# Activating the first MLP's hidden strips on ScalarE, beginning the second product sums early, and taking first-matrix pieces one at a time

## The edit

At the end of a strip VectorE forms T1 and the first part of T2 for the second piece pair ahead of the drain; the rest of T2 stays in the group. The drain becomes one 128x1024 addition in place of four 128x256 ones with bias. ScalarE does bias with relu (four 128x256 operations) and the square (one 128x1024), in the group after the split of its fourth middle piece. The strips of the first matrix that went by pairs (high, high, low, low, then the reverse) go by single pieces (high, low, then low, high). The high part of the last hidden strip's first half moves into the last pass of `mlp` on both engines.

```diff
             def up_strip(q, e, free):
-                strip(q, e, GB, xx, KT, nothing, free=free, by_pairs=True)
+                strip(q, e, GB, xx, KT, nothing, free=free)
...
+            def squared(i, k):
+
+                act.wait_ge(strip_out, outs(E_MLP + 2 * i + k + 1))
+                for j in range(SN):
+                    last = act.activation(hid[:, k, j, :], hid[:, k, j, :], ACT.Relu,
+                                          bias=prm[:, ds(COL["b1"] + 4 * k + j + 8 * i, 1)])
+                last.then_inc(hid_relu, 1)
+                act.wait_ge(hid_relu, 2 * i + k + 1)
+                act.activation(hid[:, k, :, :], hid[:, k, :, :], ACT.Square).then_inc(ff_made, 1)
+
+            def group_end(q, i, k, n):
 
                 split_group(n + 1, q + 1, 0)
                 t_high(n + 1, 1)
                 splits(q + 1, N8, (2, 3))
+                squared(i, k)
                 splits(q + 2)
...
-            def mixed_pieces(n, q, r0, buf):
+            def two_sums(n, q, r0, buf):
...
+                even, odd, made = w_raw[:, r0, 0:N8], w_raw[:, r0 + 1, 0:N8], t_raw[:, buf, :]
                 dve.wait_ge(raw_in[r0], 16 * q + 16)
                 dve.wait_ge(raw_in[r0 + 1], 16 * q + 16)
                 dve.tensor_tensor(odd[:, 0:512], even[:, 0:512], odd[:, 0:512], ALU.add).then_inc(t1_made, 1)
                 if not (isinstance(n, int) and n < 2):
                     dve.wait_ge(t_used, n - 1)
                 dve.wait_ge(t1_made, n + 1)
-                own.done(dve.tensor_tensor(made[:, 0:512], odd[:, 0:512], odd[:, 512:N8], ALU.subtract))
-                own.need()
+                return own.done(dve.tensor_tensor(made[:, 0:512], odd[:, 0:512], odd[:, 512:N8], ALU.subtract))
+
+            def two_more(r0, buf, second):
+
+                even, made = w_raw[:, r0, 0:N8], t_raw[:, buf, :]
+                own.need(second)
                 dve.tensor_tensor(made[:, 512:1536].rearrange("p (h c) -> p h c", h=2),
                                   even.rearrange("p (h c) -> p h c", h=2),
                                   made[:, 0:512].unsqueeze(1).to_broadcast([P, 2, 512]), ALU.subtract).then_inc(t_made, 1)
...
-            def activated(e, i, k, group):
+            def summed_strip(e, k, group):
 
                 dve.wait_ge(half_out, e + 1)
-                for j in range(SN):
-                    ins = dve.scalar_tensor_tensor(hid[:, k, j, :], group[:, j, 0:S],
-                                                   column("b1", 4 * k + j + 8 * i), half[:, j, :], ALU.add, ALU.add)
-                ins.then_inc(strip_out, 1)
-
-            def squared(e, k):
-                dve.wait_ge(strip_out, outs(e))
-                dve.scalar_tensor_tensor(hid[:, k, :, :], hid[:, k, :, :], 0.0, hid[:, k, :, :], ALU.max,
-                                         ALU.mult).then_inc(ff_made, 1)
+                dve.tensor_tensor(hid[:, k, :, :], group[:, :, 0:S], half[:, :, :], ALU.add).then_inc(strip_out, 1)
...
             def strip_end(q, i, k, n):
 
-                e = E_MLP + 2 * i + k
                 los(q + 2, N8, (0, 1))
-                mixed_pieces(n, q + 2, 2, 0)
+                two_more(2, 0, two_sums(n, q + 2, 2, 0))
                 lo(q + 2, 2)
-                activated(e, i, k, GB)
+                two_sums(n + 1, q + 3, 0, 1)
+                summed_strip(E_MLP + 2 * i + k, k, GB)
                 lo(q + 2, 3)
-                squared(e + 1, k)
                 t_low(n, 0)
 
             def group_end(q, pair, n, done):
 
-                mixed_pieces(n + 1, q + 1, 0, 1)
+                two_more(0, 1, None)
                 los(q + 1, N8, (0, 1))
```

More of the change, by code:

```diff
@@ L239, in build @@
         t1_made, t_made, t_hi, t_lo, t_used = (sem(n) for n in ("t1_made", "t_made", "t_hi", "t_lo", "t_used"))
-        s_made, s_hi, s_lo = sem("s_made"), sem("s_hi"), sem("s_lo")
+        hid_relu, s_made, s_hi, s_lo = sem("hid_relu"), sem("s_made"), sem("s_hi"), sem("s_lo")
         q_zero, q_out, q_kept = sem("q_zero"), sem("q_out"), sem("q_kept")
@@ L1292, in strip_end @@
                 t_high(n, 0)
-            def group_end(q, n):
+            def squared(i, k):
[7 more added lines that the diff above has]
+            def group_end(q, i, k, n):
                 split_group(n + 1, q + 1, 0)
@@ L1306, in next_inputs_of, with mlp @@
                 act.activation(s_hi_of, half[:, :, :], ACT.Copy).then_inc(s_hi, 1)
-            def mlp(i):
+            def mlp(i, between=None):
                 q, n = 8 * i + 80, 4 * i - 2
-                group_end(q, n)
+                group_end(q, i + 1, 0, n)
+                if between is not None:
+                    between()
                 splits(q + 3)
                 strip_end(q + 2, E_MLP + 2 * i + 3, 1, None, n + 2)
-                group_end(q + 4, n + 2)
+                group_end(q + 4, i + 1, 1, n + 2)
             splits(76)
@@ L1318, in _ @@
             splits(77)
+            squared(0, 0)
             splits(78)
             halves(E_MLP + 1, 4 * 76 + 8, GA)
+            squared(0, 1)
             next_inputs_of(0)
@@ L1335, in _ @@
             splits(82, N8, (2, 3))
+            squared(1, 0)
             splits(83)
             strip_end(82, E_MLP + 3, 1, None, 0)
-            group_end(84, 0)
+            group_end(84, 1, 1, 0)
             next_inputs_of(1)
@@ L1346, in _ @@
                 strip_end(8 * i + 94, E_MLP + 2 * i + 6, 0, i + 2, 4 * i + 6)
-            ff_high(ff_last, 7, 0)
-            mlp(6)
+            mlp(6, lambda: ff_high(ff_last, 7, 0))
             ff_high(ff_last, 7, 1)
@@ L1943, in add_sums @@
                 add_tokens(2 * pair + nn, sums_of(nn), None, None)
-            def mixed_pieces(n, q, r0, buf):
-                even, odd = w_raw[:, r0, 0:N8], w_raw[:, r0 + 1, 0:N8]
-                made = t_raw[:, buf, :]
+            def two_sums(n, q, r0, buf):
+                even, odd, made = w_raw[:, r0, 0:N8], w_raw[:, r0 + 1, 0:N8], t_raw[:, buf, :]
                 dve.wait_ge(raw_in[r0], 16 * q + 16)
@@ L2052, in _ @@
             los(76, N8, (0, 1, 2))
-            activated(E_MLP, 0, 0, GB)
+            summed_strip(E_MLP, 0, GB)
             lo(76, 3)
-            squared(E_MLP + 1, 0)
             los(77)
             los(78, N8, (0, 1, 2))
-            activated(E_MLP + 1, 0, 1, GA)
+            summed_strip(E_MLP + 1, 1, GA)
             lo(78, 3)
-            squared(E_MLP + 2, 1)
             next_inputs_of(0, 78)
             los(80, N8, (0, 1, 2))
-            activated(E_MLP + 2, 1, 0, GB)
+            summed_strip(E_MLP + 2, 0, GB)
             lo(80, 3)
-            squared(E_MLP + 3, 0)
             los(81)
@@ L2086, in _ @@
                 own.leave(5)
-            ff_low(ff_last, 7, 0)
             def first_pair():
+                ff_low(ff_last, 7, 0)
                 combined(0)
```

## The computation

```python
def first_block(...):
    ...
    ff = jnp.square(jax.nn.relu(jnp.einsum('bsd,df->bsf', h, mlp_w1) + mlp_b1))
    ff_out = jnp.einsum('bsf,fd->bsd', ff, mlp_w2) + mlp_b2
    h = layer_norm(ALPHA * h + ff_out, ln2_g, ln2_b)
    return h
```

## Where the time went without the edit

| what | kernel before |
|---|---|
| median of three runs | 2662.54 us |
| profiled execution, its own time | 2665.61 us |
| its span in the trace | 2663.8 us |
| TensorE matmul busy | 2625.3 us (99%) |
| VectorE busy | 1903.8 us (71%) |
| ScalarE busy | 1403.6 us (53%) |
| mean granted TensorE clock | 0.999 |
| HBM traffic over the span | 185 GB/s |

### One profiled run, no edit

One profiled execution on the slowest core, in us unless ns is written; L12 is line 12 of the kernel. 1 busy time (PEld: TensorE's weight loads), 2 busy tenths in 40 slices (PEclk: granted clock), 3 DMA queues, 4 the chain that ended last, 5 costly groups with the idle time before them and its releaser, 6 DMA issues.

```text
span 2663.8 us, 40298 instructions
## 1 busy us (share of the span) xinstructions
PE 2625.3 (99%) x14301; PEld 2262.6 (85%) x14301; DVE 1903.8 (71%) x2031; ACT 1403.6 (53%) x1621; POOL 39.8 (1%) x31
## 2 busy tenths in 40 slices
PE   9999999999999999999999999999999999999999
PEld 8888888888888888888888878878888888888888
DVE  7788876544454658778887987997666666666667
ACT  5767765444444545444444545587554444444444
POOL 0000000000000100000000001000000000000000
PEclk9999999999999999999999999999999999999999
DMA  7555555555655555556565564544555555555554
GB/s 262 183 182 189 189 188 192 199 181 189 202 198 198 172 178 174 191 178 204 173 195 183 189 197 155 171 142 132 177 190 189 189 189 189 189 188 189 189 189 168
DMA packets 133891, 494.15 MB, mean 186 GB/s; under 512 B 14864, under 2 KB 15376, under 8 KB 133776
## 3 DMA queue, kind: packets, MB, share of 16 engines
q1 hardware_dynamic: 133776, 492.62, 56.2%
HBM read 490.46 MB, written 2.10 MB: 185 GB/s over the span
## 4 chain that ended last, share of the span: by engine, by line
PE 85%; DVE 7%; ACT 3%; issue 3%; DMA 1%; DVEq 0%; SPq 0%; ACTq 0%
PE ps_b L464 22%; PE ps_a L464 14%; PE ps_b L475 11%; PE ps_a L475 7%; PE ps_a L574 4%; PE ps_a L575 4%; PE ps_a L573 4%; PE ps_b L573 4%; PE ps_b L575 4%; PE ps_b L574 4%; DVE w_lo L1552 2%; ACT w_hi L1017 1%; DMA w_raw<-w_dram 1%; DVE tlo L1576 1%; PE ps_b L954 1%
## 5 line engine op out<-in xcount | busy, mean ns | idle before, releaser
L1552 DVE TENSOR_TENSOR w_lo<-w_raw,w_hi 128x1024 fp32r<-128x1024 f32 (+1 forms) x908 | 1117.9, 1250 | 606.8 <-ACT w_hi L1017 597.8
L1017 ACT ACTIVATE w_hi<-w_raw 128x1024 fp32r<-128x1024 f32 (+1 forms) x908 | 966.7, 1075 | 1108.6 <-PE ps_b L464 210.2
L464 PE MATMUL ps_b<-xx,w_hi 128*128 128x512 f32 x1632 | 395.2, 393 | 5.7 <-DVE xx L1869 2.3
L464 PEld LDWEIGHTS ps_b<-xx,w_hi 128*128 128x128 f32 x1632 | 300.1, 189 | 68.7 <-issue 5.8
L475 PEld LDWEIGHTS ps_b<-xx,w_lo 128*128 128x128 f32 x1632 | 208.4, 192 | 6.9
L475 PE MATMUL ps_b<-xx,w_lo 128*128 128x256 f32 x1632 | 211.4, 283 | 0.0
L464 PE MATMUL ps_a<-x,w_hi 128*128 128x512 f32 x704 | 165.9, 390 | 0.0
L464 PE MATMUL ps_b<-x,w_hi 128*128 128x512 f32 x704 | 165.5, 390 | 0.0
L464 PE MATMUL ps_a<-xx,w_hi 128*128 128x512 f32 x672 | 163.7, 392 | 0.0
L464 PEld LDWEIGHTS ps_b<-x,w_hi 128*128 128x128 f32 x704 | 130.8, 188 | 26.2
L464 PEld LDWEIGHTS ps_a<-x,w_hi 128*128 128x128 f32 x704 | 130.7, 188 | 26.1
(11 more groups left out here) (367 smaller groups left out, 4159.0 us busy)
## 6 DMA issues: line engine op xcount, KB each, us to landing
w_raw<-w_dram SPq DMA_DIRECT2D x836, 512.0 KB, 3.3
w_raw<-w_dram SPq DMA_DIRECT2D x72, 640.0 KB, 4.0
zz<-x_dram SPq DMA_DIRECT2D x8, 256.0 KB, 5.0
x_res<-x_dram SPq DMA_DIRECT2D x4, 512.0 KB, 4.4
out_dram<-res SPq DMA_DIRECT2D x3, 512.0 KB, 2.8
out_dram<-res SPq DMA_DIRECT2D x4, 128.0 KB, 2.1
const<-const_dram SPq DMA_DIRECT2D x1, 449.0 KB, 6.2
prm<-prm_dram SPq DMA_DIRECT2D x1, 308.0 KB, 6.7
```

The source lines that it names most:

```text
L464: last = nc.tensor.matmul(group[:, j, :], w_hi[:, r, o * P:o * P + P], moving(src, at + k), start=begins and k == 0, stop=not begins and k ...
L1017: act.activation(w_hi[:, r, 0:width], w_raw[:, r, 0:width], ACT.Copy).then_inc(hi_done, 1)
L1552: dve.tensor_tensor(w_lo[:, r, 0:width], w_raw[:, r, 0:width], w_hi[:, r, 0:width].bitcast(F32), ALU.subtract).then_inc(lo_even if r % 2 = ...
```

## Expected

TensorE was taken to bound the kernel, losing one wait in each of 13 groups; removing wait and slow matmuls, 13 x (1.46 to 1.75) = 19 to 23 us, gave 2642 us, range 2637 to 2652.

## Timing with the edit

Change in run time: -1.1%.

The kernel after takes 2634.2 us (median of four runs, 2633.66 to 2634.88) against 2663.01 us for the kernel before in the same comparison: 28.8 us less, ratio 0.9893, 95% interval 0.9876 to 0.9910. The forecast had 2642 us and a range of 2637 to 2652 us.

The account below looks back on a forecast made before the run.

Parts of the forecast that it names:

- the 3.0 us taken from VectorE's list and the slack: Between drain and second pair's low part, VectorE sheds some 3.0 us, twice the wait; low part ready over 1 us early.
- ScalarE's load is harmless: ScalarE takes on about 2.6 us a strip where it idled 1.17 us; splits move some 1 us, covered by earlier group start.
- taking first-matrix pieces one at a time: First-matrix strips by single pieces ask for first low parts earlier but release ring slots earlier; nothing counted.
- the cost of a stop: At the second piece pair's first product, TensorE loses 1.46 us a group, 1.46 to 1.75 us with slow matmuls after it.
- the slow first matmuls after each stop: TensorE's first matmuls behind each group's stop run slow; removing this saves perhaps 0.1 to 0.3 us a group.
- The chain: VectorE's unbroken list from the strip's drain, 1188.08 to about 1197.3 us, delivers the second pair's low part late to TensorE.
- T1 and T2 fit into the idle time ahead of the drain: At a strip's end, T1 and T2 go into the 1.49 us in which VectorE idles ahead of the drain.
- its slower outcome: T1 and T2 await raw pieces, delaying drain; late splits: 2.2 us new waits in 13 groups, about 2671 us; slower 0.05.

## Looking back

### Why the prediction was right in its mechanism and 8 us short

**Main cause.** The forecast was 2642 us, 20.5 us less than before; measured were 2634.2 us, 28.8 us less. TensorE had stopped once in each of 13 groups for the low part of the second piece pair, which VectorE delivered late because it ran drain, square and weight sums first. The change shortens VectorE's list from the drain to that low part from 9.3 to 6.3 us; the stop (19.0 us in the wait rows) is gone, and the 13 stretches of seven-product matmuls (42 matmuls each) fall from 149.33 to 123.76 us. That is 25.6 of the 29.4 us by which the two profiled executions differ in this MLP (28.8 us over the whole kernel by the medians). That it is VectorE's list is shown: with the first-matrix strips by pairs again but both VectorE edits kept, the kernel takes 2635.54 us, and with single pieces alone 2664.58 us, which is the time of before. Moving the activation to ScalarE without the early sums gives 2641.8 us, the early sums alone 2653.45 us.

**Right: the 3.0 us taken from VectorE's list and the slack.** Forecast 3.0 us and a low part ready over 1 us early; the traces show 9.3 less 6.3 us, and a low part ready 0.8 to 1.6 us early, over 1 us in ten of the 13 groups.

**Right: ScalarE's load is harmless.** Forecast 2.6 us a strip, measured 2.7 us, and no wait of TensorE follows. The forecast also counted nothing for taking first-matrix pieces one at a time, and that held in the time (2664.58 us with this edit alone, against 2664.16 us).

**Wrong: the cost of a stop.** The forecast took 1.46 us a group from the wait row and added "the slow first matmuls after each stop, perhaps 0.1 to 0.3 us a group". This term was too small. A stretch lost 1.97 us (149.33 less 123.76, over 13), so 0.51 us a group, 6.6 us in all, is not in any wait row. By start times, as a mean of the 13 groups, about 0.16 us is the stop itself, which is longer than its row says, 0.10 us the start behind it, 0.16 us lies where the sums of the two pairs are first used, and 0.08 us is spread. One stop in TensorE's timeline of the kernel before shows it:

```profile
1240.00 0.39 PE L731 MATMUL ps_a<-tlo,ff 128*128 128x512 f32 x1
1240.23 0.40 PE L732 MATMUL ps_a<-thi,ff 128*128 128x512 f32 x1
1242.01 0.50 PE L730 MATMUL ps_b<-w_hi,ff 128*128 128x512 f32 x1 [1.38 <-DVE w_lo L1552]
1242.35 0.39 PE L731 MATMUL ps_b<-w_lo,ff 128*128 128x512 f32 x1
...
1244.64 0.39 PE L732 MATMUL ps_a<-w_hi,w_lo 128*128 128x512 f32 x1
1244.91 0.47 PE L730 MATMUL ps_b<-thi,w_hi 128*128 128x512 f32 x1
1245.21 0.39 PE L731 MATMUL ps_b<-tlo,w_hi 128*128 128x512 f32 x1
```

The idle of 1.38 us is counted from the end of the record before, 0.40 us behind its start, while matmuls in full flow start 0.227 us apart. From start to start the stop is 1.78 us, so it costs 1.55 us: the row leaves out 0.17 us. The next start comes 0.34 us later (0.11 over), and the place where the second pair's sums are first used shows 0.27 and 0.31 us (0.04 and 0.08 over). At the first pair's sums of the same group one start came 0.08 us late, and the 0.10 us that remain of this group's 1.96 us are spread over starts of 0.23 us. After the change the starts at these places are again 0.22 to 0.23 us apart.

The late starts at the sums are not an after-effect of the stop. VectorE's timeline of before has, for the second pair,

```profile
1243.01 1.75 DVE L1576 TENSOR_TENSOR tlo<-t_raw,thi 128x1536 fp32r<-128x1536 f32 x1
```

so these sums are ready at 1244.76 us, 0.15 us ahead of their first product (1244.91). Wherever they ended 0.15 to 0.19 us ahead, a start came 0.04 to 0.08 us late; so it is also with the activation moved to ScalarE and the early sums left out, where there is next to no stop. Where they ended 0.28 us ahead (the first pair's in three groups of before) or 0.7 us and more (all groups of after), none did. So these late starts go with late deliveries of VectorE's list, too small for a wait row.

The Trainium skill's page "Perfetto Trace Analysis", section "Tensor Engine Instruction (MATMUL, LD_WEIGHTS)", says that the end of a TensorE record is estimated from the instruction's size and not observed. The trace fits that, though it cannot prove it: records of 0.39 us start 0.227 us apart. Idle time counted from such ends is too small by their difference, 0.16 us.

**Left out: the waits for the products' drain.** The forecast had no term for TensorE's starts of strips that waited for VectorE's `q_acc` additions (four stops). The wait rows of before have them:

```profile
PE ps_b L464 <- DVE q_acc L2001: 1.4, 3, 0.9
PE ps_b L573 <- DVE q_acc L2001: 0.4, 1, 0.4
```

VectorE's earlier list ends these too: the plain products up to the next strip take 136.00 instead of 138.44 us, 2.4 us less. Another 1.4 us lie in the strips (0.5) and the last products (0.9); what they come from was not followed up. The forecast lacked 8.3 us by the medians and 8.9 us by the profiled executions. Of the latter 5.1 us are stops priced too low (25.6 less 20.5) and 3.8 us lie outside the seven-product stretches, where it counted nothing. The stretches alone would have given about 2637.4 us (2663.0 less 25.6, an estimate), just inside the range of 2637 to 2652 us; both together put the time below it. The chain was the right one, priced by its wait row almost alone.

**Half right: T1 and T2 fit into the idle time ahead of the drain.** In the kernel after they do in five of 13 groups (idle 0.19 us ahead of the drain). In the other eight T1 waits 0.15 to 0.82 us for a raw piece and the drain starts late, as the forecast feared for its slower outcome, but TensorE stops nowhere. With the early sums alone T1 waited 0.94 us at one such strip, the drain started 0.8 us late and TensorE stopped at the first pair's sums instead, 7.4 us in 13 stops. What the early sums need beside them is the shorter list that the move to ScalarE gives.

**Open.** The profiled executions differ by 31.3 us in span, 29.4 us of it from the first seven-product group to the end of the second matrix; the 1.9 us outside lie ahead of it (0.6) and behind it (1.3), where the two programs differ little, and were not followed up, since the medians differ by 28.8 us. The move of the last hidden strip's first half was not measured alone; it bears on one stop, at about 1.2 us.

### What to carry to other kernels

Price a stop of TensorE from start to start of its matmuls, against the spacing in full flow, and not from the idle time in a wait row: here 13 stops of 1.46 us by the rows stood in stretches that lost 1.97 us each, and some 0.16 us of the difference lay at other operands of the same list that came just in time. When an engine feeds TensorE through one ordered list, write down every deadline on that list; moving work forward helps the deadline behind it and delays those it now precedes, while moving work to an idle engine helps all of them. Two edits of one list do not add up: here 10.7 and 22.4 us apart gave 28.6 us together.

### What the runs showed of the hardware

Behind a stop the next start of TensorE came 0.34 us later, against 0.227 us in the kernel without stops, at a granted clock of 1.00 in both stretches. Where sums became ready 0.15 us ahead of their first product, the start behind it came 0.31 us later with no stop in a wait row; where they were ready 0.28 us ahead or more, it came after 0.23 to 0.24 us.

ScalarE took 1.69 us for four back-to-back operations on 128x256 floats with bias and relu, about what VectorE needed for four of its own that added two tiles and the bias (1.66 us), and 1.06 us for a square of 128x1024, which VectorE did in 1.22 us together with the relu. The move costs more engine time than it frees, since VectorE keeps one addition of 1.22 us: ScalarE is busy 41.6 us longer (1445.2 against 1403.6 us) and VectorE 24.3 us less (1879.5 against 1903.8 us). It pays because nothing waits for the time added on ScalarE.
